# Sparse attention of a two-layer fp32 model: heads in pairs through a four-step pipeline, the compressed branch between the projections, and bias rows read in reverse

## The diff under test

- Bias: each head's row is stored once (one DMA of 16 rows of 384), early. It is read back so that partition p begins at element p, which gives the rows of the tile in reverse. At the start of the sparse attention eight fp32 matmuls with a reversed identity (`flip`) turn the 16 tiles the right way round, each followed by a ScalarE copy back to on-chip memory: four ahead of the first projection, four behind it.
- Projections: the queries and keys are made by `columns` in the order compressed keys, selection and window keys, queries 0 to 3, queries 4 to 7, and `proj_rows` last. The compressed branch's steps stand between them. The meeting of all engines behind it is gone.
- Heads: pairs of heads (2i, 2i+1), eight pairs. The two heads' queries lie on partitions 0 to 63 and 64 to 127; their score matmuls are issued next to each other, and so are their value matmuls, whose outputs are the two halves of the partitions of one bank. Each transposed half head is one bank, with one ScalarE copy of 128 x 512 where there were copies of 384 and of 128 columns. The high and low parts of a pair are split in one operation each.
- Order: in each step TensorE has scores(i+1), values(i-2), turns of i-1; ScalarE has exponents(i), copies of i-1, high(i-2); VectorE has low(i-3), weights(i-1), maxima(i+1).

The diff, cut to its core:

```diff
-        scratch = nc.dram_tensor("bias_scratch", (16, P, 512), F32)
+        scratch = nc.dram_tensor("bias_scratch", (16, 384), F32)
...
-
-        def store_bias(head, used):
+            store_bias()
+
+        def store_bias():
 
             @block.gpsimd
             def _(pool):
                 pool.wait_ge(bias_done, 2)
-                pool.wait_ge(a_used, used)
-                pool.dma_start(bass.AP(scratch, head * P * 512, [[P * 512, 1], [513, P], [1, 384]]),
-                               bias_row[head:head + 1, :].unsqueeze(1).to_broadcast((1, P, 384))).then_inc(bias_stored, 16)
+                pool.dma_start(bass.AP(scratch, 0, [[384, 16], [1, 384]]), bias_row[:, :]).then_inc(bias_stored, 16)
...
-                pool.dma_start(bias8[:, :, :], bass.AP(scratch, P - 1, [[512, P], [P * 512, 16], [1, T]])
+                pool.dma_start(bias8[:, :, :], bass.AP(scratch, 0, [[1, P], [384, 16], [1, T]])
...
-            z = xn[:, :, :].rearrange("p b (g t) -> p b g t", g=G4)
+            z = raw_b[:, :, :].rearrange("p b (g t) -> p b g t", g=G4)
...
-            prT = piece(6204, 2, 2, 512)
-            pr = piece(9216, 3, 2, 512)
+            prT = [z[:, :, :].rearrange("p e (b n) -> p e b n", b=2) for z in (xn, raw_b)]
+            pr = [piece(8192, 2, 2, 512), piece(10240, 2, 2, 512), piece(2048, 2, 2, 512)]
             w = a["nsa_w_in_2"][0]
-
-            proj_T(lambda i, s, u: cols_dyn(w, i, s, u), 6, lambda i, s: pT[:, bass.ds(i * 4 + 2 * s, 2), :])
-            c_ks, c_kw = 1536, 2048
-            proj_T(lambda i, s, u: w[:, (c_ks, c_kw)[s] + u * P:(c_ks, c_kw)[s] + u * P + P].rearrange("(k p) n -> p k n", p=P),
-                   2, lambda i, s: pT[:, 12 + 2 * s:14 + 2 * s, :])
+            n_cmp = G4 * NCMP
+
+            def flip_bias(ns):
+
+                @block.tensor
+                def _(pe):
+                    for n in ns:
+                        if n >= 4:
+                            pe.wait_ge(act_done, m["bias", n - 4])
+                        m["flip", n] = done("pe", pe.matmul(bank[n % 4][:, :], flip[:, :], flat(bias8[:, 2 * n:2 * n + 2, :]),
+                                                            start=True, stop=True))
+
+            def keep_bias(ns):
+
+                @block.scalar
+                def _(act):
+                    for n in ns:
+                        act.wait_ge(pe_done, m["flip", n])
+                        m["bias", n] = done("act", act.activation(flat(bias8[:, 2 * n:2 * n + 2, :]), bank[n % 4][:, :], ACT.Copy))
+
+            def columns(tile, *starts):
+
+                proj_T(lambda i, s, u: w[:, starts[s] + u * P:starts[s] + u * P + P].rearrange("(k p) n -> p k n", p=P),
+                       2, lambda i, s: pT[:, tile + 2 * s:tile + 2 * s + 2, :])
+
+            @block.tensor
+            def _(pe):
+                pe.wait_ge(nsa_loaded, 80)
+            flip_bias(range(4))
+            keep_bias(range(4))
+            columns(8, 1024, 1280)
+            flip_bias(range(4, 8))
             moved = npt[0] + 2
 
+
             @block.vector
             def _(dve):
                 dve.wait_ge(pt_read, moved)
-                dve.wait_ge(pool_done, x_free[0])
                 for b in range(2):
                     for e in range(2):
                         src = pT[64 * e:64 * e + 64, 8 + 2 * b:10 + 2 * b, :]
                         dve.tensor_copy(z[0:64, b, e:G4:2, :], src)
                         m["z"] = done("dve", dve.tensor_copy(z[64:P, b, e:G4:2, 0:T - 1], src[:, :, 1:T]))
 
-            ready = proj_rows(w[:, 1792:2608], KC, 816, parts=((0, 256), (512, 816)))
+            def windows(b):
+
+                @block.vector
+                def _(dve):
+                    dve.wait_ge(dve_done, m["z"])
+                    for j in range(16):
+                        ins = dve.tensor_scalar(zp[:, b, j, :].rearrange("p (g n) -> p g n", g=G4),
+                                                z[:, b, :, 2 * j:2 * j + 16 * (NCMP - 1) + 1:16],
+                                                pc("cmp_pos", 16 * b + j), None, ALU.add)
+                    m["zp", b] = done("dve", ins)
+
+            columns(12, 1536, 2048)
+            keep_bias(range(4, 8))
+            moved = npt[0] + 2
+            windows(0)
+            columns(0, 0, 256)
 
             @block.scalar
             def _(act):
+                act.wait_ge(pt_read, moved)
+                for b in range(2):
+                    for e in range(2):
+                        src = pT[64 * e:64 * e + 64, 12 + 2 * b:14 + 2 * b, :]
+                        for f in range(2):
+                            dst = (ks[64 * f:64 * f + 64, e:G4:2, NCMP:NCMP + T], kw[64 * f:64 * f + 64, e:G4:2, :])[b]
+                            m["keys"] = done("act", act.activation(dst, src, ACT.Copy))
+            windows(1)
+
+
+            @block.tensor
+            def _(pe):
+                for b in range(2):
+                    pe.wait_ge(dve_done, m["zp", b])
+                    for j in range(16):
+                        ins = pe.matmul(bank[6 + b][0:n_cmp, 0:P], zp[:, b, j, :], w1[:, b, j, :], start=(j == 0), stop=(j == 15))
+                    m["hid", b] = done("pe", ins)
+            columns(4, 512, 768)
+            moved = npt[0] + 2
+
+            @block.scalar
+            def _(act):
+                for b in range(2):
+                    act.wait_ge(pe_done, m["hid", b])
+                    m["hid_t", b] = done("act", act.activation(hid_t[0:n_cmp, b, :], bank[6 + b][0:n_cmp, 0:P], ACT.Copy))
+
+            @block.tensor
+            def _(pe):
+                for b in range(2):
+                    pe.wait_ge(act_done, m["hid_t", b])
+                    m["turn", b] = done("pe", pe.transpose(bank[6 + b][:, 0:n_cmp], hid_t[0:n_cmp, b, :], ident[0:n_cmp, 0:n_cmp]))
+
+            @block.scalar
+            def _(act):
+                for b in range(2):
+                    act.wait_ge(pe_done, m["turn", b])
+                    m["gelu"] = done("act", act.activation(hid[:, b, :], bank[6 + b][:, 0:n_cmp], ACT.Gelu_apprx_tanh))
+
+            @block.tensor
+            def _(pe):
+                pe.wait_ge(act_done, m["bias", 7])
+            ready = proj_rows(w[:, 1792:2608], KC, 816, parts=((0, 256), (512, 816)))
+
+            @block.tensor
+            def _(pe):
+                pe.wait_ge(act_done, m["gelu"])
+                pe.wait_ge(pt_read, moved)
+                for f in range(2):
+                    pe.matmul(bank[6][64 * f:64 * f + 64, 0:n_cmp], w2[:, 0, :], hid[:, 0, :], start=True, stop=True)
+                for g in range(G4):
+                    ins = pe.matmul(bank[7][0:NCMP, g * HD:g * HD + HD], hid[:, 1, g * NCMP:g * NCMP + NCMP], w2[:, 1, :],
+                                    start=True, stop=True)
+                m["kc"] = done("pe", ins)
...
+                m["ks"] = done("act", act.activation(ks[:, :, 0:NCMP], bank[6][:, 0:n_cmp].rearrange("p (g n) -> p g n", g=G4), ACT.Copy))
+                act.activation(vc[0:NCMP, :], bank[7][0:NCMP, 0:T], ACT.Copy)
...
-                dve.tensor_scalar(gates[:, :, :], gates[:, :, :], 0.5, 0.5, ALU.mult, ALU.add)
...
-            @block.tensor
-            def _(pe):
-                pe.wait_ge(nsa_loaded, 80)
-                pe.wait_ge(pt_read, moved)
-                for b in range(2):
-                    pe.wait_ge(dve_done, m["zp", b])
-                    for j in range(16):
-                        ins = pe.matmul(bank[4 + b][0:G4 * NCMP, 0:P], zp[:, b, j, :], w1[:, b, j, :], start=(j == 0), stop=(j == 15))
-                    m["hid", b] = done("pe", ins)
...
-                act.activation(vc[0:NCMP, :], bank[4][0:NCMP, 0:T], ACT.Copy)
-            end_phase()
+                V(dve, dve.tensor_scalar(gates[:, :, :], gates[:, :, :], 0.5, 0.5, ALU.mult, ALU.add))
...
-            def scores(h):
-                g, q = h // 4, slice(64 * (h % 2), 64 * (h % 2) + 64)
-                c = 64 + 32 * (h % 3)
...
+            def scores(i):
+
+                g = i // 2
 
                 @block.tensor
                 def _(pe):
-                    if h >= 2:
-                        pe.wait_ge(dve_done, m["max", h - 2])
+                    if i == 0:
+                        pe.wait_ge(act_done, m["g"])
+                        pe.wait_ge(act_done, m["ks"])
+                        pe.wait_ge(act_done, m["keys"])
+                    else:
+                        pe.wait_ge(dve_done, m["max", i - 1])
                     for cols, t, _ in full:
-                        query = pT[q, h // 2, t * P:t * P + P]
-                        pe.matmul(bank[h % 2][:, t * s1:t * s1 + NCMP + t * P + P], query, ks[q, g, 0:NCMP + t * P + P],
-                                  start=True, stop=True)
-                        ins = pe.matmul(bank[2 + h % 2][:, cols], query, kw[q, g, 0:t * P + P], start=True, stop=True)
-                    m["s", h] = done("pe", ins)
-
-                @block.vector
```

(267 more changed lines are left out.)

26 lines of the change are left out of this document (3 added, 23 removed).

## The program it belongs to

```
B, T = 1, 256; 16 query heads of 64, 4 key/value groups; CMP_STRIDE 16, CMP_LEN 32
h = x @ w_in                       # 1024 -> 1024 q, 6 x 256 keys/values, 48 gates
compress(z, pos, w1, w2):
    blk = concat([ch[:, :-1], ch[:, 1:]]) + pos        # 15 blocks of 32 tokens
    hid = gelu(einsum('bnlgd,lde->bnge', blk, w1))
    return einsum('bnge,ed->bgnd', hid, w2)
l_c = q . kc * scale + rel_bias(t - cmp_end);   p_c = masked_softmax(l_c)
l_s = q . ks * scale + rel_bias(t - s);         p_s = masked_softmax(l_s)
l_w = q . kw * scale + rel_bias(t - s);         p_w = masked_softmax(l_w)
o = g0 * p_c @ vc + g1 * p_s @ vs + g2 * p_w @ vw
return o @ w_out
```

## The kernel as it stood

| | |
|---|---|
| median of 3 (lowest to highest) | 2378.05 us (2376.87 to 2385.35) |
| profiled execution, its time | 2384.2 us |
| its span | 2382.4 us |
| PE busy / DVE busy / ACT busy | 2211.9 / 1580.0 / 1090.7 us |
| mean granted TensorE clock | 0.958 of full speed |
| HBM read, written | 355.67 MB, 4.19 MB |
| chain that ended last: PE, DVE, DMA, ACT | 76%, 10%, 4%, 4% |

### Its profile

How to read it: one execution, slowest core, us unless ns; L and a number is a source line. 1 busy time by engine, 2 the same in 40 slices (tenths; PEclk the granted TensorE clock), 3 DMA queues, 4 the chain that set the end, 5 groups by cost and what they waited for, 6 DMA issues and landing times.

```text
span 2382.4 us, 36612 instructions
## 1 busy us (share of the span) xinstructions
PE 2211.9 (93%) x12963; PEld 1871.7 (79%) x12963; DVE 1580.0 (66%) x2547; ACT 1090.7 (46%) x1607; POOL 190.6 (8%) x197
## 2 busy tenths in 40 slices
PE   7999979899999969899999987899999999879997
PEld 6888968787788756788888785578878888877885
DVE  6775773667777664677777654568768764476775
ACT  5554722555444454555444355545534444413442
POOL 1001150000000010000000010001001002041101
PEclk9999998999999987999999997899999999999998
DMA  7664512899666332766666460047657663505762
GB/s 227 189 188 123 144 47 64 154 195 206 183 189 189 107 108 79 226 189 186 173 190 186 113 179 1 1 148 214 185 159 203 186 190 108 177 18 160 210 185 79
DMA packets 475349, 360.94 MB, mean 152 GB/s; under 512 B 13804, under 2 KB 440184, under 8 KB 475272
## 3 DMA queue, kind: packets, MB, share of 16 engines
q1 hardware_dynamic: 470112, 344.83, 50.1%
q0 software_dynamic: 4688, 14.88, 4.4%
q10 hardware_dynamic: 472, 0.20, 0.0%
HBM read 355.67 MB, written 4.19 MB: 151 GB/s over the span
## 4 chain that ended last, share of the span: by engine, by line
PE 76%; DVE 10%; DMA 4%; ACT 4%; issue 3%; POOL 2%; SPq 1%; PEldq 0%; ACTq 0%; DVEq 0%; PEld 0%; POOLq 0%
PE bank L812 25%; PE bank L844 18%; PE bank L814 13%; PE bank L467 5%; PE bank L421 5%; DMA raw_a<-in_ffn_w_up 4%; DVE lo_a L344 2%; ACT arena L2465 1%; ACT hi_a L338 1%; DVE x_res L508 1%; PE bank L1021 1%; PE bank L2514 1%; DVE stat L657 1%; PE bank L2487 1%; PE bank L2188 1%
## 5 line engine op out<-in xcount | busy, mean ns | idle before, releaser
L812 PE MATMUL bank<-act_split,hi_a 128*128 128x512 f32 x2816 | 1007.6, 400 | 12.4 <-DVE lo_a L344 7.5
L814 PE MATMUL bank<-act_split,lo_a 128*128 128x256 f32 x2816 | 792.5, 281 | 0.0
L344 DVE TENSOR_TENSOR lo_a<-raw_a,hi_a 128x1024 fp32r<-128x1024 f32 x484 | 577.4, 1230 | 217.2 <-ACT hi_a L338 215.8
L812 PEld LDWEIGHTS bank<-act_split,hi_a 128*128 128x128 f32 x2816 | 531.8, 189 | 145.9 <-DVE lo_a L344 9.2
L338 ACT ACTIVATE hi_a<-raw_a 128x1024 fp32r<-128x1024 f32 x484 | 499.6, 1057 | 176.4 <-PE bank L814 68.5
L814 PEld LDWEIGHTS bank<-act_split,lo_a 128*128 128x128 f32 x2816 | 534.3, 190 | 6.8 <-issue 0.7
L779 DVE TENSOR_REDUCE hf<-bank 128x256 f32<-128x512 f32 x176 | 121.4, 690 | 284.0 <-PE bank L814 284.0
L748 ACT ACTIVATE hi_b<-raw_b 128x1024 fp32r<-128x1024 f32 x176 | 186.4, 1059 | 205.5 <-PE bank L844 205.5
L844 PE MATMUL bank<-hi_b,h_hi 128*128 128x512 f32 x704 | 276.1, 392 | 0.0
L844 PE MATMUL bank<-lo_b,h_hi 128*128 128x512 f32 x704 | 275.9, 392 | 0.0
L844 PE MATMUL bank<-hi_b,h_lo 128*128 128x512 f32 x704 | 274.0, 389 | 0.0
(11 more groups left out here) (428 smaller groups left out, 2476.1 us busy)
## 6 DMA issues: line engine op xcount, KB each, us to landing
raw_a<-in_ffn_w_gate SPq DMA_DIRECT2D x176, 512.0 KB, 5.0
raw_a<-in_ffn_w_up SPq DMA_DIRECT2D x176, 512.0 KB, 6.1
raw_b<-in_ffn_w_down SPq DMA_DIRECT2D x176, 512.0 KB, 3.8
raw_a<-in_hgrn_w_in SPq DMA_DIRECT2D x32, 512.0 KB, 4.7
raw_a<-in_even_w_in SPq DMA_DIRECT2D x24, 512.0 KB, 4.6
raw_a<-in_nsa_w_in SPq DMA_DIRECT2D x16, 512.0 KB, 4.6
raw_a<-in_even_w_out SPq DMA_DIRECT2D x8, 512.0 KB, 4.3
raw_a<-in_odd_w_out SPq DMA_DIRECT2D x8, 512.0 KB, 4.8
```

The lines of the kernel that those rows point to most:

```text
L344: dve.tensor_tensor(lo_a[:, slot, :], raw_a[:, slot, :], hi_a[:, slot, :].bitcast(F32), ALU.subtract).then_inc(a_lo_done, 1)
L812: pe.matmul(parts[:, :].rearrange("p (m t) -> p m t", m=2), hi_a[:, n % 4, w], act_split[:, :, k, :], start=(k == 0), stop=False)
L814: return pe.matmul(parts[:, 0:T], lo_a[:, n % 4, w], act_hi[:, k, :], start=False, stop=(k == KC - 1))
```

## Expected

The prediction took the heads to be bound by a latency loop through ScalarE and VectorE, and by low-clock TensorE. Gains of 32 us (heads), 5 us (before them) and 4 us (bias stores) sum to 41 us; forecast 2338 us, range 2324 to 2354.

## Timing with the edit

New time over old: 0.9749, so faster.

The changed kernel takes 2315.34 us (2311.76 to 2319.81, 4 runs) against 2377.46 us before: a ratio of 0.9749 (95% interval 0.973 to 0.9768), 62 us less. The forecast was 2338 us with a range down to 2324 us.

What follows compares the result with a forecast made beforehand.

Steps and rivals of the forecast that it cites:

- Loop of latencies before: 16 heads before the change: no engine full, bound by latencies through ScalarE and VectorE, and low-clock TensorE; 7.25 us a head.
- ScalarE at 7.5 us a pair: Heads in the new order: ScalarE needs 4.7 us of exponentials and an estimated 2.8 us of copies a pair.
- VectorE, taken at about 7.2 us a pair: Heads in the new order: VectorE's work a pair, predicted to come close to ScalarE's 7.5 us.
- 9 us a pair because TensorE's clock would be as mixed as before: Heads: 8 pairs at 9 us plus 12 us of filling and draining give 84 us, 32 us less.
- the filling and draining: Heads: 12 us added to the eight pairs for starting and emptying the new pipeline.
- Array halves overlap: Heads: TensorE's paired scores and values overlap; halving their 3.7 us a head leaves about 6 us a pair at full clock.
- 5 us in front of the heads: Behind the last projection: 18 us mostly move; compressed products (8.5 us), flips (3.4 us) and a fill stay; about 5 less.
- 4 us for the bias stores: Dropping the 128-fold bias-row stores removes most of a DMA wait, of which TensorE felt about 4 us.
- the forecast 41 us: Whole kernel: sum of the predicted gains in the heads, in front of them and from the bias stores.

## Review

### Why the time fell further than predicted

**The main cause.** The 16 heads went from 117.9 to 69.3 us, and the larger part of that comes from VectorE's order: it no longer weights a head between that head's exponentials and the next head's maxima. ScalarE therefore no longer waits for maxima and runs without a gap, at 6.84 us for two heads. With nothing but the weighting put back ahead of the next maxima, two heads took 10.81 us, the 16 heads 98.7 us, and the kernel was 29 us slower. The array halves are the second part: with the same order and the two heads' matmuls issued apart, TensorE became the full engine at 8.16 us for two heads, the 16 heads took 84.0 us, and the kernel was 14 us slower. The pairs alone gained nothing: with the whole old order around them the 16 heads took 121.5 us. That the halves count only once the order has moved the limit to about 7 us is argued from these periods, since 8.16 us lies under the 10.81 us of the old VectorE order. No run had single heads in the new order. The third part lies outside the sparse attention: the 16 wide bias stores had cost the second FFN 10.5 us.

**Loop of latencies before: right.** The prediction said that no engine was full and that the heads were bound by a loop through ScalarE and VectorE, and by TensorE where its clock is low. The kernel before shows the loop itself, at 5.95 us from one head's exponentials to the next head's. The run with the weighting put back shows it again: 10.81 us for a pair, where 4.65 us of exponentials, 3.4 us of weighting and 3.1 us of maxima had been added up to 11.2 us ahead of it.

**ScalarE at 7.5 us a pair: right in kind, 0.7 us too high.** It is 6.84 us. The copies and the split take 1.92 + 0.27 us, not 2.8 us. Durations of neighbouring ScalarE operations overlap, so their sum is too long: a fused copy is listed with 0.61 us and comes every 0.48 us. The step from one start to the next is the price. VectorE, taken at about 7.2 us a pair, was busy for 24.31 of 28 us in the middle of the heads, about 5.9 us a pair.

**9 us a pair because TensorE's clock would be as mixed as before: the step that failed.** Eight pairs came out 8 x (9 - 6.84) = 17.3 us shorter, of which 12 us are the surcharge from ScalarE's 7.5 us to 9 us for the clock and 5.3 us ScalarE's own size. Against that the filling and draining took 14.6 us, not 12, and the 16 heads before took 117.9 us, not 116. The prediction carried the granted clock of 0.74 to 0.79 over to the new stage as if it were a property of the stage. In the changed kernel it was 0.74 in the first 20 us and 1.00 over the four pairs that followed, with TensorE busy for 23.65 of 28 us. At full clock TensorE needs 1.56 us for scores, 2.03 us for values and about 2 us for turns, 5.6 us in all, less than ScalarE's 6.84 us. What a full pair costs at half clock no run shows: at a granted clock of 0.50, from 1428 to 1434 us, ScalarE ran the exponentials of the first two pairs and had no copies to wait for yet.

**Array halves overlap: right.** A pair's value matmuls took 2.03 us together and 4.04 us apart. Its scores took 1.56 and 2.13 us. The Trainium skill, "TensorE: Matmul & The Clock Gate", section "Why this matters for your kernels", states that matmuls with narrow outputs run at the same time once their outputs lie on different groups of columns. For 64 columns each and full 128 rows the trace agrees, with the factor 4.04/2.03 = 2.0.

**5 us in front of the heads: right, 5.5 us.** The compressed products and the flips stayed on TensorE. From the end of the last projection to the first scores it was 16.9 us before and is 2.6 us now, 14.3 us less. In the chain ahead of it 7.13 us of compressed products and 3.43 us of flips behind the first projection came in, as predicted (3.4 us). The flips ahead of the first projection stand in the chain with 3.43 us too, but most of that was waiting before: the way from the norm to the first projection grew by only 0.6 us. The last projection itself became 1.6 us shorter, at a granted clock of 1.00 instead of 0.85.

**4 us for the bias stores: right cause, size missed by more than half.** It was 10.5 us in the second FFN; with the stores put back alone it took 203.6 us again, as before. The prediction priced one DMA wait of 11.6 us, of which TensorE felt about 4 us, and left out the seven others of 8 to 12 us each that stand ahead of it in the chain. TensorE's busy time hides such a loss: between 440 and 572 us it showed 126.0 of 132 us before, 6 us of idle, while it had 646 matmul records instead of 694, 7% less work, which is 9 us. The cause is the sum of the DMA shares. The stores took 44.7% of the 16 engines and the weights want 68%. With the stores at half the rate the sum was 0.90, and the FFN lost nothing.

**Sum.** Of the 25 us by which the two traces differ more than the forecast 41 us, 16.6 us lie in the heads (48.6 instead of 32), 6.5 us in the second FFN, 0.5 us in front of the heads, and 3.8 us in the stretch from the second FFN to the sparse attention, which the prediction did not name; small losses elsewhere take 2.5 us back. Of those 3.8 us, 3.7 us lie in the latent attention of the first stack, although no store runs in it. It took 152.4 us before, 151.9 us with the stores put back, 150.4 us with the stores at half the rate and 148.5 to 148.7 us in the changed kernel and the four variants without stores. TensorE's granted clock moves with it: over the same 25 us of that stage it was 0.59, 0.59, 0.66 and 0.73. So these 3.7 us are a lower clock for longer, and they come with the stores. How stores that ended more than 200 us earlier bring that about stays open.

### What to carry over

In a chain of engines that hand one unit of work to each other, look for the in-order queue that does late work of unit i between early work of i and of i+1, and move it one step back: here this one line was worth 29 us, and overlapping TensorE's matmuls 14 us. Price an engine's period by the distance between starts in the timeline, ask what will be full next, and do not carry a granted clock from a stage with gaps into one without. For a side stream of DMAs add the shares of the engines and compare with 1 (0.90 cost nothing here, 1.13 cost 10.5 us), and measure what a stall cost by records in a window, not by busy time.

### What the runs showed of the chip

- Sixteen stores of 192 KB from one partition to DRAM, in rows of 1.5 KB, took 44.7% of the 16 DMA engines for 15 of them in 132 us: 3.9 us of all engines each. The weight loads moved 22.90 MB with 55.8% of them in the same window. For each byte a store thus cost 6.5 times as much (2.83 MB in 59 us, 22.9 MB in 74 us).
- The granted clock of the heads was 0.65 with TensorE busy for 45.3 of 83 us (old order, new pairs), 0.79 with 38.0 of 60 us (weighting first), 1.00 with 23.65 of 28 us (changed kernel) and 1.00 with 24 of 24 us (halves apart). The kernel before had 0.79 with 46.1 of 57 us, so the busy share alone does not fix it.
- The granted clock differed in a stage whose instructions were the same: 0.59 over 25 us of the latent attention in the kernel before and in the changed kernel with the stores put back, 0.73 in the changed kernel, with TensorE busy throughout. It cost 3.7 us.
